# v's LayerNorm five tiles earlier, the low parts of the last gate's weights at two places

## The edit

v's mean and variance products go from tiles 37 and 42 to 32 and 36, with v's centring, scaling and square moved up among fewer taps of the last pair; turn, mix and c_mean products follow five or six tiles earlier, and c_var goes from tile 59 (in B) to 54 (in GATES). ScalarE's square for c_var is now made after tile 52 instead of after all gates. The high parts of B's first chunks move from tiles 48 and 50 to 50 and 51; B's first four low parts, so far partly inside the mix loop, all come after c's sum. The mixing bias is added by three instructions instead of four. In the tail, the low parts of G's first split chunk are made at tile 126, in one go, instead of at 125 with two left for behind the last tile; the high parts of its second chunk are made after tile 126 instead of 127. norm2 goes one tile later. The first loads stay as they are.

```diff
-AUX_AT = {"v_mean": 37, "v_var": 42, "turn0": 47, "turn1": 47, "turn2": 48,
-          "mix0": 50, "mix1": 51, "mix2": 52, "mix3": 53, "c_mean": 55, "c_var": 59,
-          "norm2": FIRST["F1"] + 2, "norm3": FIRST["G"] + 2}
+AUX_AT = {"v_mean": 32, "v_var": 36, "turn0": 42, "turn1": 42, "turn2": 43,
+          "mix0": 44, "mix1": 45, "mix2": 47, "mix3": 48, "c_mean": 49, "c_var": 54,
+          "norm2": FIRST["F1"] + 3, "norm3": FIRST["G"] + 2}
...
-B_HIGH_AT, B_LOW_AT = (48, 50, 54, 55, 57, 58), (49, 51, 55, 55, 57, 58)
+B_HIGH_AT, B_LOW_AT = (50, 51, 53, 54, 57, 58), (55, 55, 55, 55, 57, 58)
...
         _low = [_high, _high]
-        if stage_of_chunk(_c) == "G" and not _middle:
-
-            _high, _low = FIRST["G"] - 1, [FIRST["G"], FIRST["G"]]
-        elif not _middle:
+        if stage_of_chunk(_c) == "G":
+
+            _low = [FIRST["G"], FIRST["G"]] if not _middle else [FIRST["G"] - 2] * 2
+        if stage_of_chunk(_c) == "F2" and not _middle:
             HIGH_BEFORE.setdefault(_high, []).append(_q)
...
# ScalarE: the same steps, now one function called after each tile of U and of GATES
+            def beside(j):
+
+                if j == V_SQUARE_AT:
                     act.wait_ge(v_centred, 1)
                     act.activation(vsq[:, :, :], vt[:, :, :], ACT.Square).then_inc(v_squared, 1)
...
+                if j == C_SQUARE_AT:
+                    act.wait_ge(c_centred, 1)
+                    act.activation(sq[:, :, 0:N], xa[:, :, :], ACT.Square).then_inc(c_squared, 1)
...
-            act.wait_ge(c_centred, 1)
-            act.activation(sq[:, :, 0:N], xa[:, :, :], ACT.Square).then_inc(c_squared, 1)
             high_parts(HIGH_AFTER[FIRST["B"] + 1])
...
# VectorE
             sum_tiles(vt, N, KB, vsq)
-            convolve(3, 0, 5)
+            convolve(3, 0, 4)
             wait_aux(dve, "v_mean")
             dve.tensor_tensor(vt[:, :, :], vt[:, :, :], over_tiles(aux_bank("v_mean")[:, 0:N], KB), ALU.subtract).then_inc(v_centred, 1)
-            convolve(3, 5, 10)
+            convolve(3, 4, 8)
             dve.wait_ge(v_squared, 1)
             sum_tiles(vsq, N, KB, vsq)
-            convolve(3, 10, 18)
+            convolve(3, 8, 15)
             inverse("v_var")
             dve.tensor_tensor(vt[:, :, :], vt[:, :, :], over_tiles(rstd[:, 0:N], KB), ALU.mult).then_inc(v_scaled, 1)
-            convolve(3, 18, TAPS)
+            convolve(3, 15, TAPS)
...
-                for c, p0, p1, off, g in ((0, 0, P, 0, 0), (1, 0, P // 2, CHUNK, 0), (1, P // 2, P, 2 * CHUNK, 1), (2, 0, P, 3 * CHUNK, 1)):
-                    dve.tensor_tensor(gb[p0:p1, 3 * q + c, 0:CHUNK], ps[p0:p1, off:off + CHUNK], bs_p[p0:p1, 2 * q + g, :], ALU.add).then_inc(mixed, 1)
-                dve.wait_ge(mixed, 1 + 4 * (q + 1))
+                parts = ps.rearrange("p (c t) -> p c t", t=CHUNK)
+                dve.tensor_tensor(gb[:, 3 * q:3 * q + 3:2, 0:CHUNK], parts[:, 0:4:3, :], bs_p[:, 2 * q:2 * q + 2, :], ALU.add).then_inc(mixed, 1)
+                for g, rows in enumerate((slice(0, P // 2), slice(P // 2, P))):
+                    dve.tensor_tensor(gb[rows, 3 * q + 1, 0:CHUNK], parts[rows, 1 + g, :], bs_p[rows, 2 * q + g, :], ALU.add).then_inc(mixed, 1)
+                dve.wait_ge(mixed, 1 + 3 * (q + 1))
                 tiles = slice(3 * q, 3 * q + 3)
                 dve.tensor_tensor(gb[:, tiles, :], gb[:, tiles, :], u[:, tiles, :], ALU.mult).then_inc(gb_done, 1)
-                for _ in low_parts(AUX_AT[name] - 1):
-                    pass
                 dve.wait_ge(gb_done, q + 1)
                 to_f16(gb_16[:, tiles, :], gb[:, tiles, :], gb_16_done)
...
+            dve.wait_ge(c_squared, 1)
+            sum_tiles(sq, N, KD, sq)
             for _ in low_parts(FIRST["B"] - 1):
                 pass
-            dve.wait_ge(c_squared, 1)
-            sum_tiles(sq, N, KD, sq)
...
                 add_halves(j, i, x2[:, i, :], x1[:, i, :], x2_half, x2_done)
-                parts = low_parts(j)
-                if i == KD - 3:
-
-                    behind = parts
-                    next(parts), next(parts)
-                else:
-                    for _ in parts:
-                        pass
+                for _ in low_parts(j):
+                    pass
                 ple_rows_16(i)
-            for _ in behind:
-                pass
...
-V_SQUARE_AT, V_ROOT_AT, VN_AT, TURN_AT = 37, 41, 43, 46
-GB_HIGH_AT = 51
+V_SQUARE_AT, V_ROOT_AT, VN_AT, TURN_AT = 32, 35, 38, 41
+GB_HIGH_AT, C_SQUARE_AT = 48, 52
```

More of the change, by code:

```diff
@@ L347, in build @@
         aux_read |= {f"turn{g}": (v_turned, g + 1) for g in range(3)}
-        aux_read |= {f"mix{q}": (mixed, 1 + 4 * (q + 1)) for q in range(4)}
+        aux_read |= {f"mix{q}": (mixed, 1 + 3 * (q + 1)) for q in range(4)}
         AUX_NAMES = list(AUX)
@@ L660, in _ @@
             act.dma_start(io["window"], window_rows).then_inc(glu_stored, 16)
-            for i in range(KB):
-                evacuate("U", i, u[:, i, :], ACT.Gelu_apprx_tanh, col(B_U, i), u_done)
-                if FIRST["U"] + i == V_SQUARE_AT:
+            def beside(j):
+                if j == V_SQUARE_AT:
                     act.wait_ge(v_centred, 1)
                     act.activation(vsq[:, :, :], vt[:, :, :], ACT.Square).then_inc(v_squared, 1)
[L666 to L669, removed]
                 if j == V_ROOT_AT:
@@ L686, in _ @@
                     act.activation(gb_hl[:, 3 * q:3 * q + 3, 0, :], gb[:, 3 * q:3 * q + 3, :], ACT.Copy).then_inc(gb_hi_done, 1)
+                if j == C_SQUARE_AT:
+                    act.wait_ge(c_centred, 1)
+                    act.activation(sq[:, :, 0:N], xa[:, :, :], ACT.Square).then_inc(c_squared, 1)
+            for i in range(KB):
+                evacuate("U", i, u[:, i, :], ACT.Gelu_apprx_tanh, col(B_U, i), u_done)
+                beside(FIRST["U"] + i)
+            for i in range(2 * KD):
+                j = FIRST["GATES"] + i
+                dst = (gate_a, gate_b)[i % 2]
+                evacuate("GATES", i, dst[:, i // 2, :], ACT.Sigmoid, col((B_GA, B_GB)[i % 2], i // 2), gate_done)
+                beside(j)
                 high_parts(HIGH_AFTER.get(j, []))
-            act.wait_ge(c_centred, 1)
-            act.activation(sq[:, :, 0:N], xa[:, :, :], ACT.Square).then_inc(c_squared, 1)
             high_parts(HIGH_AFTER[FIRST["B"] + 1])
```

## The computation

```python
h = _rmsnorm(x, g_mix)
z = h @ w_in + b_in                       # a_lin, a_gate, u, v, g_a, g_b
glu = a_lin * jax.nn.sigmoid(a_gate)
ya = _depthwise_causal_conv(conv_in, conv_w, conv_b)
ya = jax.nn.silu(_layernorm(ya, ln_a_g, ln_a_b)) @ w_a_out
zb = jax.nn.gelu(zb)
u = zb[..., :C_B]
v = _layernorm(zb[..., C_B:], ln_v_g, ln_v_b)
yb = (u * _chunk_spatial_mix(v, w_s, b_s)) @ w_b_out
m = jax.nn.sigmoid(g_a) * ya + jax.nn.sigmoid(g_b) * yb
x = x + m @ w_o
x = x + jnp.square(jax.nn.relu(_rmsnorm(x, g_ffn) @ w_ff1)) @ w_ff2
gate = jax.nn.sigmoid(_rmsnorm(x, g_ple) @ w_ple_gate + b_ple_gate)
x = x + gate * (p_l @ w_ple)              # then a final RMSNorm
```

## The kernel as it stood

| | before |
|---|---|
| median of 3 runs | 299.12 us (298.88 to 299.29) |
| the profiled execution | 301.95 us, slowest core's span 300.2 us |
| spans of the eight cores | 294.5 to 300.2 us |
| busy: PE, DVE, ACT, POOL | 95%, 84%, 55%, 18% |
| DMA | 87.16 MB, mean 290 GB/s |

### Its profile

One profiled execution on the slowest core, in us unless ns is written; L12 is line 12 of the kernel. 1 busy time (PEld: TensorE's weight loads), 2 busy tenths in 40 slices (PEclk: granted clock), 3 DMA queues, 4 the chain that ended last, 5 costly groups with the idle time before them and its releaser, 6 DMA issues.

```text
span 300.2 us, 6602 instructions; the slowest of 8 cores (294.5 to 300.2 us)
## 1 busy us (share of the span) xinstructions
PE 286.0 (95%) x2634; PEld 280.7 (93%) x2634; DVE 251.7 (84%) x572; ACT 164.7 (55%) x302; POOL 54.9 (18%) x91
## 2 busy tenths in 40 slices
PE   8899999999999996999999999999999999999792
PEld 8799999999999996989999999999999899999791
DVE  1559999999379945999779789999999999982984
ACT  3422113112237816298354796877768688871583
POOL 1021422000000000410046470342423100110100
PEclk9999999999999999799999999999999999999998
DMA  6999999999999999999998999999999999991001
GB/s 159 317 325 319 275 285 333 345 322 347 320 320 345 326 354 284 282 297 329 333 306 293 288 343 330 326 336 293 344 331 333 342 342 334 349 364 71 0 3 72
DMA packets 13711, 87.16 MB, mean 290 GB/s; under 512 B 1648, under 2 KB 2416, under 8 KB 3824
## 3 DMA queue, kind: packets, MB, share of 16 engines
q1 hardware_dynamic: 12240, 83.70, 85.3%
q10 hardware_dynamic: 1440, 3.04, 3.5%
HBM read 85.13 MB, written 1.60 MB: 289 GB/s over the span
## 4 chain that ended last, share of the span: by engine, by line
PE 49%; DVE 32%; DMA 10%; ACT 5%; issue 2%; POOL 1%; DVEq 0%; ACTq 0%
PE acc L431 28%; DVE w_lo L936 17%; PE acc L456 14%; DMA weights_ring<-weights_in 7%; PE acc L464 7%; DMA x<-x_in 3%; DVE halves L1043 2%; ACT w_hi L622 2%; DVE relu L1048 2%; DVE f L929 1%; DVE sq L823 1%; DVE gb L947 1%; DVE rstd L841 1%; DVE m L992 1%; DVE gb L929 1%
## 5 line engine op out<-in xcount | busy, mean ns | idle before, releaser
L936 DVE SCALAR_TENSOR_TENSOR w_lo<-weights_ring,w_hi 128x1024 f16<-128x1024 f32 x80 | 99.8, 1286 | 4.4 <-ACT w_hi L622 4.3
L431 PE MATMUL acc<-h,weights_ring 128*128 128x132 f32 (+1 forms) x832 | 101.2, 282 | 0.0
L431 PEld LDWEIGHTS acc<-h,weights_ring 128*128 128x128 f32 x832 | 100.4, 191 | 0.0
L622 ACT ACTIVATE w_hi<-weights_ring 128x1024 fp32r<-128x1024 f32 x80 | 79.6, 1046 | 11.3 <-DMA weights_ring<-weights_in 7.9
L884 DVE SCALAR_TENSOR_TENSOR acc<-glu,taps,acc 128x128 f32<-128x128 f32 x232 | 60.6, 347 | 0.0
L456 PE MATMUL acc<-f_hl,w_hi 128*128 128x264 f32 x256 | 35.4, 290 | 0.6 <-DVE f L929 0.6
L456 PE MATMUL acc<-xg_hl,w_hi 128*128 128x264 f32 x224 | 33.8, 293 | 0.0
L456 PEld LDWEIGHTS acc<-f_hl,w_hi 128*128 128x128 f32 x256 | 32.2, 189 | 0.8 <-POOL f_hl L792 0.8
L456 PEld LDWEIGHTS acc<-xg_hl,w_hi 128*128 128x128 f32 x224 | 28.8, 189 | 0.0
L792 POOL TENSOR_TENSOR f_hl<-f,f_hl 128x264 fp32r<-128x264 f32 x16 | 16.0, 999 | 37.9 <-ACT f L726 37.9
L431 PE MATMUL acc<-gate_b,weights_ring 128*128 128x132 f32 x160 | 19.1, 278 | 0.0
(11 more groups left out here) (130 smaller groups left out, 341.4 us busy)
## 6 DMA issues: line engine op xcount, KB each, us to landing
weights_ring<-weights_in SPq DMA_DIRECT2D x77, 1024.0 KB, 14.4
weights_ring<-first_tiles_in SPq DMA_DIRECT2D x4, 512.0 KB, 9.7
v_out<-vn ACTq DMA_DIRECT2D x1, 792.0 KB, 10.5
wm<-ws_t_in ACTq DMA_DIRECT2D x1, 512.0 KB, 10.1
bs_p<-bs_p_in ACTq DMA_DIRECT2D x1, 512.0 KB, 20.3
x<-x_in SPq DMA_DIRECT2D x1, 324.0 KB, 4.7
x<-x_in ACTq DMA_DIRECT2D x1, 324.0 KB, 8.5
y_out<-m SPq DMA_DIRECT2D x1, 264.0 KB, 2.1
```

The source lines that it names most:

```text
L431: last = pe.matmul(bank(j, n), w, operand(k), start=k == 0, stop=k == depth - 1)
L622: act.activation(high, raw, ACT.Copy, scale=UP).then_inc(w_hi_done, 1)
L936: dve.scalar_tensor_tensor(out=lower, in0=raw, scalar=UP, in1=high.bitcast(F32), op0=ALU.mult, op1=ALU.subtract).then_inc(w_lo_done, 1)
```

## Timing with the edit

Change in run time: +0.37%.

The changed kernel takes 300.58 us in the median of 20 runs, the kernel before 299.16 us over as many; the ratio is 1.0037, 95% interval 1.0022 to 1.0052. It is slower, by about 1.1 us by that ratio. (Executions in which cores of a die ran at a clearly lower clock on average, five of the changed kernel's 20, are left out of every ratio and, from here on, of every median: without them it takes 300.39 us.)

The account below looks back on a forecast made before the run. TensorE, busy 95% of the span, was taken to bound the kernel, with gains only in its few waits and the tail. Middle near zero, tail -1.9: 299.1 - 1.9 = 297.2 us, range 294.8 to 299.3.

Parts of the forecast that it names:

- the old wait: Mix stage, fourth mixing product: 2.30 us wait plus about 2 us of lower clock goes; about -4 us, with some gb_hl wait.
- the wait for gb_hl: TensorE's later wait for B's input: 0.7 us of it goes, stated together with the about -4 us in the mix stage.
- the new wait: c_var's product at tile 54, its square behind tile 52 and two chunks of high parts on ScalarE: about 3 us.
- The clock behind it: Lower clock after the wait at c_var's product: perhaps 1 us more; the kernel's middle so comes out near zero.
- The path to the other side: Waits at c_var and v_var both lower the clock, B starts 3 us later: 300.2 us; slower had chance 0.13.
- v_var's product: At tile 36 it comes before square and folds are through: a new wait of about 0.9 us.
- The tail: G's first-chunk low parts fit VectorE's idle time, second chunk's high parts come earlier; norm3's sum no longer delayed: -1.9 us.

## Afterwards

### Why the prediction was wrong

The forecast was 297.2 us, faster by 1.9; the kernel took 300.4 us and became slower by 1.1 us by the ratio.

**The main cause.** The product for c's variance was moved from tile 59 to tile 54, while the square that feeds it stayed on ScalarE behind two chunks of high parts of 2.0 us each. TensorE therefore stood 2.72 us in front of tile 54 on all eight cores, and on seven of them the granted clock fell after it, so that the next two tiles took 4.92 to 5.43 us (6.49 us on one) instead of 3.76 us. With that product alone put back at tile 59 the kernel took 295.83 us, and with the square alone made ahead of the high parts 296.17 us, against 300.39 us for the change as it stands and about 299.2 to 299.6 us for the kernel before. The rest of the change, taken together, is a gain, and the tail alone may account for nearly all of it; this one wait outweighs it.

**The step that failed: the price of the old wait.** The prediction took 4 us for the wait at the fourth mixing product and the lower clock behind it, from the trace of the slowest core. That wait is real there (2.30 us, and two tiles in 4.81 us instead of 3.77 us), but of the eight cores only this one had it: on this core the transfer of B's first chunk landed late enough to hold ScalarE 6.91 us; on the other seven ScalarE waited between nothing and 4.07 us for the same chunk, and the product came without a wait. A second execution of the same middle, in the kernel with only the tail changed, shows the wait on none of eight cores. The time is that of the slowest core, and even in that execution the next slowest core, held up at other places, took 298.7 us against 300.2 us: taking the wait away could have won 1.5 us there, not 4. A sign stood on the page: that execution took 301.95 us, and the kernel's median was 299.12 us. On the other cores there was nothing to win at that place, so against the new wait, which all eight cores have, stood only the going of the wait for gb_hl, B's input in two parts, in B's first tile. The prediction set the two against each other and got zero; the median core moved by +3.2 us up to the tail.

**The new wait was foreseen and its size was right.** Worked out was "about 3 us" from ScalarE's queue; it is 2.72 us. (The 8.6 us in that sum hold 1.5 us more than the 4.0 and 3.1 us that it takes from rows; from ScalarE's reading out of tile 50 to the product the trace has 8.1 us.) The clock behind it was put at 1 us and costs 1.2 to 1.7 us on six cores, 2.7 us on one and nothing on another. The path to the other side, that this wait makes the kernel slower, was thus the right one; it was put down as the unlikely case because of the 4 us set against it. That its 300.2 us lies so near the measured time is in part luck: it had B start 3 us later, while B started 6.1 us later on the median core and 2.6 us came back inside B.

**The smaller terms.** v_var's product was to wait 0.9 us and waits 0.42 us; one transposing product waits another 0.4 us, which was not foreseen. The wait for gb_hl was priced at 0.7 us from the slowest core and is 0.65 to 2.60 us over the cores, so on most of them its going was worth more than forecast.

**The tail was right.** Low parts of 2.63 us were moved from behind F2's last tile into VectorE's idle time, and norm3's product came without its wait of 1.93 us on every core; the distance from G's first tiles to that product fell from 5.74 to 3.73 us. With the tail alone changed the kernel took 296.32 us, against 299.61 us before; by the ratio that is a gain of 3.1 us (1.8 to 4.4), so 1.9 us is inside the interval but may be too small. On one core of the kernel before, the clock fell behind the old wait, and the work up to the last gate tiles took 7.82 us instead of 6.25 us, which the forecast left out.

**What was suspected and is not the cause.** Between 117 and 132 us the DMA share fell to between 0.57 and 0.79. With c_var's product back at tile 59 the low parts that free the ring's slots came just as late (123.6 us), and the share on the eight cores was 0.94 to 1.00: the transfers stood still because TensorE did.

### What to carry to other kernels

Price a wait from all cores before counting it as a gain: one that only the core of the profile shows, behind a transfer's landing, may not be there in the typical execution, while the wait that followed from program order here stood on all eight cores. When a product is moved forward, follow its input back through each in-order engine and move every step of that chain too; here the square was ready to run 7.8 us before ScalarE came to it, and two tiles' difference in its place was worth over 4 us (296.17 us against 300.39 us). A change whose parts act in different stages is best read by stage, since on the median core a gain of 2 us in the tail hid behind a loss of 3.

### What the runs showed of the hardware

The clock's answer to a wait is not fixed. After the same wait of 2.72 us one core's two tiles ran wholly at the upper level (granted clock 1.00, 2.4 GHz), six took 4.92 to 5.43 us, and one 6.49 us, where the granted clock was 0.55 between 125 and 130 us, so that most of that work ran at 1.2 GHz. In the kernel before, a wait of 2.60 us on core 2 left the clock at 1.00 between 117 and 132 us, and one of 2.40 us on core 4 brought it to 0.89. A shorter wait can cost it too: behind the 1.93 us in front of norm3's product it fell to 0.83 on core 2 (275 to 285 us), where the longer wait had left it up, and on none of the other seven. The Trainium skill, page "TensorE: Matmul & The Clock Gate", section "What's actually happening", says that the window over which the monitor behind the clock watches TensorE runs freely and isn't set anew when a kernel starts; different answers to the same wait agree with that, and no run here shows the phase itself.

ScalarE took its work strictly in order: the square, whose input was there at 112.92 us, ran at 120.69 us although the engine stood idle for 1.23 and 1.00 us in front of two tile evacuations in between. The same page of the Trainium skill, in its opening table, calls ScalarE's queue a strict FIFO; the trace agrees.
